# Attention's first head: rows 0 to 3 are scored ahead of the second turn, and the second turn, the values and the third turn move behind them

## The chip, the cores and the metric

The kernel runs on one core of a Trainium2 chip. A core has five engines with an instruction queue each, which run in order and wait for each other through semaphores: TensorE (PE in the rows; its weight loads are PEld), VectorE (DVE), ScalarE (ACT), GpSimd (POOL) and SyncE (SP), which here only issues DMAs. The matmul results lie in PSUM, everything else on the core in SBUF, inputs and outputs in HBM. The metric is the device time of one execution in microseconds.

## The reference

One layer of a hybrid decoder for a prompt of 2048 tokens and, beside it, for 8 sequences that decode one token each against 4096 cached ones. What matters here is the prompt's forgetting attention, 8 heads of 64:

```python
def fox_prompt(q, k, v, logf):
    c = jnp.cumsum(logf, axis=1)
    ...
    def block(args):
        qi, cqi, bi = args
        s = jnp.einsum('bqhd,bkhd->bhqk', qi, k).astype(jnp.float32) * scale
        s = s + cqi[..., :, None] - ck[:, :, None, :]
        qpos = bi * Q_BLOCK + jnp.arange(Q_BLOCK)
        mask = kpos[None, :] <= qpos[:, None]
        p = jax.nn.softmax(jnp.where(mask, s, -jnp.inf), axis=-1)
        return jnp.einsum('bhqk,bkhd->bqhd', p.astype(v.dtype), v)
```

Beside it stand a gated convolution, a cross-attention of 4 heads over 256 memory tokens, and for the 8 decoding sequences an attention over cached pages of keys and values. A joint output projection and a gated feed-forward follow.

## The kernel before

The program is a chain of stages with a barrier between them: all projections (to about 536 us), attention (539 to about 1128 us), the output projection, the feed-forward. Matmuls work on pairs of numbers, a high part and a low part (`q_hi` and `q_lo`, `k_stacked` with both parts of k, `v_stacked` with both parts of v), which together carry float32.

Attention (`attend`) is laid out in slots. `attention_phases` gives for each phase a list of units (one unit: a block of 128 keys against a chunk of 512 queries) and a list of items, each with the slot of its phase behind which it stands. Every engine's program walks through the slots and writes down its share of each item, so the slots set the order on every engine, and nothing else does: an engine doesn't skip a step that waits. The first phase has no units, only items of head 0, placed by `START_AT` and `first_items`; it is called the opening below. The items are these:

- `Turn(0, "kq", j)`: 4 tiles of 128 rows, k and q side by side, are transposed on TensorE (`turn_in`, L1380) into one of three banks of `ps_turned`; ScalarE takes the high parts out (k at L1492, q at L1494 and L1495 for the first turn, at L1497 for the others), VectorE the low parts (L1577, L1580). q's high part has to stand in both halves of the partitions. For j = 0 ScalarE writes it twice; for the other turns it issues a DMA that copies it (L1499), and TensorE waits for that copy ahead of the scores of the four rows that it holds. j = 0, 1 and 2 are called the first, second and third turn here; the second holds rows 4 to 7, the third rows 8 to 11. (A row is a block of 128 queries.)
- `Piece(0, (i,), p0, p1, last)`: row i of queries against up to 1024 keys. TensorE scores it into one of two buffers of `ps_scores` (`score`, L1398, L1399, and L1401 for the causal mask), VectorE adds the decay, writes it out and takes its minimum (`lows`, L1566, two instructions), which frees the buffer. Two slots later ScalarE takes the exponential (`exps`, L1466).
- `SplitV(0)`: the values' high part on ScalarE (L1513), the low part on VectorE (L1593).

Then the units begin: TensorE turns a block of probabilities (L1424), ScalarE copies its high part (L1485), VectorE makes the low part (L1601), and three slots later TensorE multiplies it with the values. A chunk that is complete is copied (L1478), turned back, divided by VectorE (L1612) and stored by SP (L1260).

In two other places the engines do the decoding sequences' work meanwhile. ScalarE takes the exponentials of their scores in slots 1 and 2 (L1515 to L1519). GpSimd multiplies the cached value pages by them, four pages to a group, 64 groups (L1333, then additions, L1340 to L1346); SP loads each group (L1193) at a slot of its own (`page_slot`: the first three at slot 0, the fourth at 21, the fifth at 26 and then one every 5.5 slots), in the same queue in which it stores finished chunks and loads the next heads' keys, queries and values (L144 to L150). Behind the last pages GpSimd computes four blocks of the convolution (L1310 to L1318), which SP stores (L1235).

Of the kernel before, what the change touches and what calls it, by code (L numbers as in the profile page):

```python
# [932 lines left out]
Turn = namedtuple("Turn", "head side j")  # L933
SplitV = namedtuple("SplitV", "head")
# [12 lines left out]
def fox_pieces(head, rows):  # L947

    out = []
    for i in rows:  # L950
        w = (i + 1) * P
        out += [Piece(head, (i,), p0, min(w, p0 + 1024), p0 + 1024 >= w) for p0 in range(0, w, 1024)]
    return out
# [2 lines left out]
FIRST_AT = (0, 1, 3, 3, 5, 5, 6, 6, 7)  # L956
SECOND_AT = (0, 1, 2, 3, 4, 5, 7, 7)
THIRD_AT = (1, 1, 2, 3, 3, 4, 5, 7, 8, 8, 10, 14)
START_AT = (1, 2, 4, 4, 4, 4, 7, 8, 9, 9, 10, 10)
MEMORY_LEAD_AT = (1, 2, 2, 3, 4, 5, 6, 7, 11, 13)  # L960
MEMORY_AT = (0, 1, 1, 2, 3, 4, 4, 5, 6, 8)

# [15 lines left out]

def first_items():

    return [Turn(0, "kq", 0), Turn(0, "kq", 1)] + fox_pieces(0, range(0, 3)) + [SplitV(0)] + fox_pieces(0, range(3, 5)) + [Turn(0, "kq", 2)] + fox_pieces(0, range(5, 8))


def at_slots(slots, items):

    assert len(slots) == len(items)
    return list(zip(slots, items))


def attention_phases():  # L990

    heads = FH + MH
    phases = [([], at_slots(START_AT, first_items()))]
    for h in range(heads):
        units = [Unit(h, ch, j) for ch in range(NT // QCH) for j in range(unit_keys(h, ch))]
        if not is_fox(h):
            phases.append((units, at_slots(MEMORY_AT, memory_items(h + 1)) if h + 1 < heads else []))
            continue
        split = [[u for u in units if u.ch in chunks] for chunks in ((0, 1), (2,), (3,))]
        middle = fox_pieces(h, range(8, 11)) + [Turn(h, "kq", 3)] + fox_pieces(h, range(11, 12))  # L1000
        phases.append((split[0], at_slots(FIRST_AT, middle)))
        phases.append((split[1], at_slots(SECOND_AT, fox_pieces(h, range(3 * QCH, 4 * QCH)))))
        phases.append((split[2], at_slots(THIRD_AT if is_fox(h + 1) else MEMORY_LEAD_AT, lead_items(h + 1))))
    return phases
# [2406 lines left out]
```

How the kernel before makes its waits and increments, by code:

```python
def fill_constants(pool, c, causal, s):  # L105
    pool.memset(c.ident[:], 0.0).then_inc(s.const_filled, 1)
    pool.memset(causal[:], 0.0).then_inc(s.const_filled, 1)
    pool.memset(c.page_before, 1.0).then_inc(s.const_filled, 1)
    pool.memset(c.seq_of_page[:], 0.0).then_inc(s.const_filled, 1)
    pool.memset(c.ones[:], 1.0).then_inc(s.const_filled, 1)
    pool.memset(c.minus_half[:], -0.5).then_inc(s.const_filled, 1)
    pool.wait_ge(s.const_filled, 6)
    pool.affine_select(out=c.ident[:], in_=c.ident[:], compare_op=ALU.not_equal, fill=1.0, base=0,
                       pattern=[[-1, P]], channel_multiplier=1).then_inc(s.const_shaped, 1)
    pool.affine_select(out=causal[:], in_=causal[:], compare_op=ALU.is_ge, fill=NEG, base=0,
                       pattern=[[-1, P]], channel_multiplier=1).then_inc(s.const_shaped, 1)
    pool.affine_select(out=c.page_before, in_=c.page_before, compare_op=ALU.is_gt, fill=0.0,
                       base=0, pattern=[[1, P]], channel_multiplier=-1).then_inc(s.const_shaped, 1)
# [2 lines left out]
def finish_constants(dve, c, causal, s):  # L124
    dve.wait_ge(s.const_shaped, 3)
    dve.tensor_copy(c.ident_r[:], c.ident[:])
    dve.tensor_copy(c.causal_r[:], causal[:])
    dve.tensor_copy(c.fold[0:HD, :], c.ident[0:HD, 0:HD])
# [265 lines left out]
                def load_item(item):  # L395
                    if item >= RAWS:
                        sp.wait_ge(*lo_done(item - RAWS))
                    d0 = 2 * (item % 4)
```

## Time and profile before

| | |
|---|---|
| median of 3 runs | 2714.48 us (2714.26 to 2715.02) |
| profiled execution, its time | 2716.81 us |
| its span in the trace | 2715.1 us |
| TensorE's mean granted clock | 0.987 |

The profile shows one execution. Its span runs from the first instruction to the last; the execution's own time has some 1.7 us around that. Times in rows are microseconds from the span's start. A number in square brackets at the end of a timeline's row is how long the engine idled ahead of it, and what ended that ("issue": nothing that the trace has as an instruction of an engine). In a table of stretches each row has the stretch, its length, the busy time of TensorE, its weight loads, VectorE, ScalarE and GpSimd in that order (with the number of instructions), the granted clock, the busy share of the DMA engines and GB/s. A granted clock of 1.00 is TensorE's upper level, 2.4 GHz, and 0.50 the lower, 1.2 GHz.

### The profile page before, as it was taken

The numbers are of one execution on the slowest core, as the hardware profiler recorded it, in microseconds if no ns is written. First come the engines' busy times: TensorE is split into PE (matmuls) and PEld (weight loads), VectorE is DVE, ScalarE is ACT, GpSimd is POOL, SyncE is SP. The second block draws the span as 40 slices with busy tenths as digits, with TensorE's granted clock in tenths as the row PEclk, the third lists the DMA queues.
The fourth block names the chain that finished last, engine by engine and source line by source line (L and its number), as shares of the span: only waits on it lengthen the run. The fifth ranks groups of instructions, "written<-read, shape, count | busy, mean of one in ns | idle before, by whom it ended". The sixth has DMA issues, their size and how long they took to land. (4 is left out here: it accounts for less than half of the span.)

```text
span 2715.1 us, 42362 instructions
## 1 busy us (share of the span) xinstructions
PE 2602.8 (96%) x14706; PEld 2355.7 (87%) x14706; DVE 1788.4 (66%) x2317; ACT 1255.0 (46%) x2238; POOL 1712.1 (63%) x1002
## 2 busy tenths in 40 slices
PE   8999999989999998899989999999999999999998
PEld 7999898977787787787889999999999997888887
DVE  5356688488888888632376767776776674454564
ACT  4222321277777778743454444444444442222343
POOL 3486688589999999665646765677666660222232
PEclk9999999989999999999999999999999999999999
DMA  6588898666667667775635343544345546755564
GB/s 206 176 259 253 266 289 292 178 179 186 182 170 194 181 184 192 230 256 195 198 108 175 115 133 106 178 119 133 115 124 149 154 109 203 240 172 181 186 222 139
DMA packets 471718, 497.17 MB, mean 183 GB/s; under 512 B 173179, under 2 KB 360566, under 8 KB 470474
## 3 DMA queue, kind: packets, MB, share of 16 engines
q1 hardware_dynamic: 450722, 468.96, 57.4%
q10 hardware_dynamic: 20496, 24.45, 2.6%
q8 instruction: 118, 1.93, 0.3%
q0 software_dynamic: 288, 1.05, 0.1%
q14 instruction: 94, 0.77, 0.1%
HBM read 397.06 MB, written 94.16 MB: 181 GB/s over the span
## 5 line engine op out<-in xcount | busy, mean ns | idle before, releaser
L2878 PE MATMUL ps_gate_up<-h_hi,w_hi 128*128 128x344 f32 (+1 forms) x1584 | 509.0, 321 | 15.4 <-ACT stock L2652 13.1
L2879 PE MATMUL ps_gate_up<-h_lo,w_hi 128*128 128x344 f32 (+1 forms) x1584 | 506.9, 320 | 0.0
L2880 PE MATMUL ps_gate_up<-h_hi,w_lo 128*128 128x344 f32 (+1 forms) x1584 | 504.3, 318 | 0.0
L2878 PEld LDWEIGHTS ps_gate_up<-h_hi,w_hi 128*128 128x128 f32 x1584 | 298.7, 189 | 18.7 <-DVE h_lo L2734 11.4
L2880 PEld LDWEIGHTS ps_gate_up<-h_hi,w_lo 128*128 128x128 f32 x1584 | 300.4, 190 | 0.0
L2879 PEld LDWEIGHTS ps_gate_up<-h_lo,w_hi 128*128 128x128 f32 x1584 | 299.0, 189 | 0.0
L881 PE MATMUL ps_proj<-w_hi,h_lo 128*128 128x428 f32 (+1 forms) x800 | 284.4, 356 | 0.0
L2719 DVE TENSOR_TENSOR w_lo<-stock,w_hi 128x2048 fp32r<-128x2048 f32 x64 | 154.7, 2418 | 161.7 <-ACT w_hi L2610 161.7
L3072 POOL TENSOR_TENSOR stock<-common 128x512 f32<-128x512 f32 x55 | 84.2, 1538 | 265.9 <-DMA common<-in_w_down 265.7
L1601 DVE TENSOR_TENSOR split_halves<-ps_turned,split_halves 128x512 fp32r<-128x512 f32 (+1 forms) x352 | 210.6, 615 | 62.2 <-ACT split_halves L1485 59.8
L3274 PE MATMUL ps_down<-wd_hi,split_halves 128*128 128x512 f32 x616 | 241.3, 392 | 6.1 <-DVE wd_lo L3182 6.1
L3275 PE MATMUL ps_down<-wd_lo,split_halves 128*128 128x512 f32 x616 | 240.6, 391 | 0.0
L3276 PE MATMUL ps_down<-wd_hi,act_lo 128*128 128x512 f32 x616 | 240.5, 390 | 0.0
L1485 ACT ACTIVATE split_halves<-ps_turned 128x512 fp32r<-128x512 f32 (+1 forms) x352 | 186.3, 540 | 108.3 <-PE ps_turned L1424 94.4
L2564 POOL TENSOR_TENSOR stock<-common 128x512 f32<-128x512 f32 x64 | 103.8, 1622 | 191.0 <-DVE w_lo L2719 191.0
L3120 ACT ACTIVATE split_halves<-stock 128x768 fp32r<-128x768 f32 (+2 forms) x114 | 83.2, 776 | 294.6 <-PE ps_down L3276 288.1
L1424 PE MATMUL ps_turned<-ident,probs 128*128 128x128 f32 x1216 | 194.4, 277 | 16.3 <-DVE split_halves L1601 10.5
L3198 DVE TENSOR_TENSOR acc<-acc,ps_down 128x512 f32<-128x512 f32 x96 | 62.4, 685 | 203.2 <-PE ps_down L3276 203.2
L1424 PEld LDWEIGHTS ps_turned<-ident,probs 128*128 128x128 f32 x1216 | 144.1, 141 | 60.0 <-DVE split_halves L1601 24.0
L528 POOL TENSOR_TENSOR stock<-stock,q_row 128x2048 f32<-128x2048 f32 x32 | 158.5, 4963 | 29.9 <-DMA stock<-in_cache_k 29.9
L730 DVE TENSOR_REDUCE part_scores<-stock 128x32 f32<-128x2048 f32 x48 | 109.5, 2284 | 92.5 <-POOL stock L528 91.8
L1333 POOL TENSOR_TENSOR common<-common,lead 128x2048 f32<-128x2048 f32 x43 | 156.1, 3630 | 18.9 <-DMA common<-in_cache_v 18.9
(408 smaller groups left out, 7225.2 us busy)
## 6 DMA issues: line engine op xcount, KB each, us to landing
stock<-in_cache_k SPq DMA_DIRECT2D x192, 256.0 KB, 3.5
common<-in_cache_v SPq DMA_DIRECT2D x172, 256.0 KB, 3.1
stock<-act_combined SPq DMA_DIRECT2D x56, 704.0 KB, 4.3
common<-in_w_gate SPq DMA_DIRECT2D x33, 1024.0 KB, 5.4
common<-in_w_up SPq DMA_DIRECT2D x33, 1024.0 KB, 6.2
common<-in_w_down SPq DMA_DIRECT2D x44, 512.0 KB, 6.0
page_v<-in_cache_v SPq DMA_DIRECT2D x84, 256.0 KB, 3.0
common<-in_w_in SPq DMA_DIRECT2D x44, 428.0 KB, 4.7
```

The source lines that it names most:

```text
L528: pool.tensor_tensor(part, part, query, ALU.mult).then_inc(s.pool_done, 1)
L881: mm = pe.matmul(ps[:, bank, 0:w], a_lo, w_hi[:, d, :], start=False, stop=(j == 3 and d == 1))
L1333: pool.tensor_tensor(part.rearrange("p a (h d) -> p a h d", d=HD), part.rearrange("p a (h d) -> p a h d", d=HD), weights.unsqueeze(3).to_b ...
L1424: turned = pe.transpose(out[:, r * P:(r + 1) * P], probs(u.head, QCH * u.ch + r, u.j * P, (u.j + 1) * P), c.ident[:])
L1485: act.activation(a.p_hi[:, m % PARTS, r0 * P:], ps_t[:, bank_of["unit", m], r0 * P:], ACT.Copy).then_inc(s.t_hi, 1)
L1601: dve.tensor_tensor(a.p_lo[:, m % PARTS, r0 * P:], ps_t[:, bank_of["unit", m], r0 * P:], a.p_hi[:, m % PARTS, r0 * P:].bitcast(F32), ALU.s ...
L2878: pe.matmul(acc, a_hi, h_hi[:, d, :], start=d == 0 and name not in ADDS, stop=False, skip_group_check=name in ADDS)
L2879: pe.matmul(acc, a_hi, h_lo[:, d, :], start=False, stop=False, skip_group_check=name in ADDS)
L2880: mm = pe.matmul(acc, a_lo, h_hi[:, d, :], start=False, stop=d == H - 1, skip_group_check=name in ADDS)
L3274: pe.matmul(out, a_hi[:, n % 2, j, :], w_hi[:, slot, :], start=first, stop=False)
L3275: pe.matmul(out, a_hi[:, n % 2, j, :], w_lo[:, slot, :], start=False, stop=False)
L3276: mm = pe.matmul(out, a_lo[:, n % 2, j, :], w_hi[:, slot, :], start=False, stop=end)
```

## The change

Two tables change: which item of the opening stands in which order, and its slot. Before, the first two turns come together, then rows 0 to 2, the values, rows 3 and 4, the third turn, rows 5 to 7. After, the first turn is followed by rows 0 to 3, then come the second turn, rows 4 and 5, the values, row 6, the third turn and row 7. The last item stands in slot 10 as before, so the units begin in slot 14 as before.

```diff
-START_AT = (1, 2, 4, 4, 4, 4, 7, 8, 9, 9, 10, 10)
+START_AT = (1, 2, 2, 3, 3, 4, 6, 6, 7, 8, 9, 10)
...
-    return [Turn(0, "kq", 0), Turn(0, "kq", 1)] + fox_pieces(0, range(0, 3)) + [SplitV(0)] + fox_pieces(0, range(3, 5)) + [Turn(0, "kq", 2)] + fox_pieces(0, range(5, 8))
+    return [Turn(0, "kq", 0)] + fox_pieces(0, range(0, 4)) + [Turn(0, "kq", 1)] + fox_pieces(0, range(4, 6)) + [SplitV(0)] + fox_pieces(0, range(6, 7)) + [Turn(0, "kq", 2)] + fox_pieces(0, range(7, 8))
```

On TensorE, the second turn (the second four of the eight transposes of L1380 at the opening's start) goes behind row 3 (the row whose matmuls have 512 columns and the mask):

```order
 L1399 MATMUL ps_scores<-k_stacked,q_lo 128x512
 L1401 MATMUL ps_scores<-causal_r,ident_r 128x128
+L1380 MATMUL ps_turned<-ident,stock 128x128 x4
 L1398 MATMUL ps_scores<-k_stacked,q_hi 128x512
 L1399 MATMUL ps_scores<-k_stacked,q_lo 128x512
```

Before, nothing stood between rows 3 and 4; the two rows behind the turn are the first of row 4.

On ScalarE, at the opening's start, the second turn's two activations and its copy (L1499) go behind the decode exponentials (L1517 to L1519), and the values' split (L1513) leaves the place ahead of the exponentials of rows 0 to 2 (L1466):

```order
 L1515 ACTIVATE lead<-lead 128x256
-L1492 ACTIVATE k_stacked<-ps_turned 64x512
-L1497 ACTIVATE q_hi<-ps_turned 64x512
-L1499 DMA q_hi<-q_hi 64x512
 L1517 ACTIVATE lead<-lead 128x1792
 L1518 ACTIVATE mem_scores<-mem_scores 128x64
 L1519 ACTIVATE lead<-lead 8x8
-L1513 ACTIVATE v_stacked<-stock 128x16x64
+L1492 ACTIVATE k_stacked<-ps_turned 64x512
+L1497 ACTIVATE q_hi<-ps_turned 64x512
+L1499 DMA q_hi<-q_hi 64x512
 L1466 ACTIVATE probs,row_sums<-probs,low 128x128
```

The copy is still one of the first things that ScalarE does with the second turn, but the turn itself reaches it later.

On VectorE, the values' low part (L1593) stood behind the minimum of row 2 and now stands behind that of row 5 (the rows' number of columns tells them apart: row i has 128 times i + 1), and the third turn's two splits go behind row 6:

```order
+L1566 ISA probs,low<-ps_scores,stock 128x768
+L1566 ISA low 128x1
 L1593 TENSOR_TENSOR v_stacked<-stock,v_stacked 128x16x64
-L1566 ISA probs,low<-ps_scores,stock 128x512
-L1566 ISA low 128x1
-L1566 ISA probs,low<-ps_scores,stock 128x640
-L1566 ISA low 128x1
-L1577 TENSOR_TENSOR k_stacked<-ps_turned,k_stacked 64x512
-L1580 SCALAR_TENSOR_TENSOR q_lo<-ps_turned,q_hi 64x512
-L1566 ISA probs,low<-ps_scores,stock 128x768
-L1566 ISA low 128x1
```

The order of GpSimd and of SP is the same as before, row for row.

## Rows read from the trace of the kernel before

**Rows 1.** The page, part 1: busy time of each engine, share, instructions:

```profile
PE 2602.8 (96%) x14706; PEld 2355.7 (87%) x14706; DVE 1788.4 (66%) x2317; ACT 1255.0 (46%) x2238; POOL 1712.1 (63%) x1002
```

**Rows 2.** Busy us per engine in stretches; then granted clock, DMA share:

```profile
551.00:556.00 5.00, 4.57 (x14) 3.94 (x14) 4.47 (x10) 3.85 (x8) 5.00 (x2) 0.50 0.84 265
564.00:568.00 4.00, 4.00 (x18) 3.54 (x17) 2.27 (x7) 1.99 (x3) 3.84 (x3) 0.67 1.24 221
600.00:1090.00 490.00, 457.50 (x2932) 382.79 (x2933) 426.22 (x812) 376.11 (x755) 478.86 (x173) 1.00 0.67 181
```

**Rows 3.** GpSimd's waits, 540 to 1130 us: total, times, longest:

```profile
POOL common L1333 <- DMA common<-in_cache_v: 18.9, 4, 12.3
```

**Rows 4.** Timelines of GpSimd, SP, ScalarE: start us, duration us, engine, line:

```profile
582.89 3.63 POOL L1333 TENSOR_TENSOR common<-common,lead 128x2048 f32<-128x2048 f32 x1 [4.41 <-DMA common<-in_cache_v]
...
575.58 0.37 SPq L1260 DMA_DIRECT2D fox<-o_out  x1
576.71 3.64 SPq L1193 DMA_DIRECT2D common<-in_cache_v  x4
...
1123.45 0.33 SPq L1235 DMA_DIRECT2D conv<-page_v  x1
...
1126.04 0.42 ACT L1454 ACTIVATE probs<-lead 128x256 f32<-128x256 f32 x1 [4.12 <-DMA lead<-mem]
```

**Rows 5.** Timelines of ScalarE and VectorE at the opening's end:

```profile
558.02 1.15 ACT L1466 ACTIVATE probs<-probs,low 128x1024 f32<-128x1024 f32 x1 [0.77 <-DVE low L1566]
...
559.92 0.69 DVE L1601 TENSOR_TENSOR split_halves<-ps_turned,split_halves 128x512 fp32r<-128x512 f32 x1 [1.93 <-ACT split_halves L1485]
```

**Rows 6.** Timeline of TensorE in the opening:

```profile
542.89 0.41 PE L1401 MATMUL ps_scores<-causal_r,ident_r 128*128 128x128 f32 x1
...
543.64 0.31 PE L1401 MATMUL ps_scores<-causal_r,ident_r 128*128 128x128 f32 x1
545.88 0.66 PE L1398 MATMUL ps_scores<-k_stacked,q_hi 128*128 128x384 f32 x1 [1.93 <-DVE low L1566]
...
547.72 0.31 PE L1401 MATMUL ps_scores<-causal_r,ident_r 128*128 128x128 f32 x1
548.49 0.76 PE L1398 MATMUL ps_scores<-k_stacked,q_hi 128*128 128x512 f32 x1 [0.46 <-issue]
...
549.79 0.41 PE L1401 MATMUL ps_scores<-causal_r,ident_r 128*128 128x128 f32 x1
550.01 1.07 PE L1380 MATMUL ps_turned<-ident,stock 128*128 128x128 f32 x4
```

**Rows 7.** Timeline of VectorE in the opening:

```profile
545.43 0.29 DVE L1566 CUSTOM_DVE_ANT_0 probs<-ps_scores,stock 128x128 f32<-128x128 f32 x1
...
548.12 2.63 DVE L1593 TENSOR_TENSOR v_stacked<-stock,v_stacked 128x1024 fp32r<-128x1024 f32 x1 [0.56 <-ACT v_stacked L1513]
...
551.29 0.81 DVE L1566 CUSTOM_DVE_ANT_0 probs<-ps_scores,stock 128x640 f32<-128x640 f32 x1
...
552.14 0.68 DVE L1577 TENSOR_TENSOR k_stacked<-ps_turned,k_stacked 64x512 fp32r<-64x512 f32 x1
...
553.56 0.96 DVE L1566 CUSTOM_DVE_ANT_0 probs<-ps_scores,stock 128x768 f32<-128x768 f32 x1
...
554.98 1.09 DVE L1566 CUSTOM_DVE_ANT_0 probs<-ps_scores,stock 128x896 f32<-128x896 f32 x1 [0.45 <-PE ps_scores L1401]
...
556.75 1.23 DVE L1566 CUSTOM_DVE_ANT_0 probs<-ps_scores,stock 128x1024 f32<-128x1024 f32 x1 [0.68 <-PE ps_scores L1401]
```

**Rows 8.** Timeline of ScalarE's DMA issues in the opening:

```profile
544.62 0.53 ACTq L1499 DMA_DIRECT2D q_hi<-q_hi  x1
...
552.36 0.49 ACTq L1499 DMA_DIRECT2D q_hi<-q_hi  x1
```

**Rows 9.** All copies of q_hi (landing), all values' splits (ns min/median/max):

```profile
DMA to landing us min/median/max: 2.2/3.8/6.3
...
L1593 DVE TENSOR_TENSOR v_stacked<-stock,v_stacked x12: 590/2271/4491, 548.1 to 1098.5; 128x1024 fp32r<-128x1024 f32 x8, 128x128 fp32r<-128x128 f32 x4
```

## Prediction

> **What bounds the kernel now.** The page's busy times come first: TensorE is busy for 96% of the span [rows 1]. That is an average over five stages, so the table by stretches comes next. Attention's steady part, 600 to 1090 us, is a stage where GpSimd is busy for 478.86 of 490 us while TensorE has 32 us free [rows 2]: GpSimd weighs the cached value pages there, without a break. The list of waits tells what GpSimd ever waited for: 18.9 us for pages, 12.3 of it at the start, before any page is there [rows 3]. One of the later waits matters here. At 578.5 GpSimd has used up its first four page groups and idles 4.41 us; the fifth group's load is issued by SP at 576.71, behind the store of the first finished chunk of head 0 at 575.58, for which SP waited [rows 4]. At the other end of attention SP stores a convolution block at 1123.45, as soon as GpSimd has made it, and only then loads the last rows, for which ScalarE waits 4.12 us until 1126.04 [rows 4]. So the end of attention hangs on GpSimd, GpSimd's work has no gaps to speak of, and its one early gap ends when head 0's first chunk is done. A microsecond gained or lost before that chunk should be there at the end.
>
> The chunk in turn hangs on the opening, 539 to 558 us, where no engine is full. The last link there: ScalarE's exponential of row 7 starts at 558.02, after 0.77 us of waiting for VectorE's minimum of that row; VectorE then idles 1.93 us until ScalarE, behind that exponential, has copied the first turned block at 559.92 [rows 5]. I therefore ask one thing of the change: when does VectorE end the minimum of row 7? Before, it is 556.75 + 1.23 = 557.98 [rows 7].
>
> **The change, step by step.** No instruction is added or removed; the first turn and everything ahead of row 0 stay.
>
> *Second turn behind row 3.* Row 0 is scored at 542.89 + 0.41 = 543.30 as before [rows 6]. VectorE now takes its minimum at once, 0.29 us plus its read-out, and hands back the score buffer for row 2. Before, TensorE waited 1.93 us for that, until 545.88, because VectorE was splitting the second turn [rows 6]. TensorE leaves row 1 at 543.64 + 0.11, and row 2 can start at about 543.8. Rows 2 and 3 took from 545.88 to 547.72 + 0.11, 1.95 us [rows 6], so the second turn starts at about 545.75. So far the change gains: row 3 is scored about 2 us earlier.
>
> *Its copy.* Every turn but the first ends in a DMA that ScalarE issues, which copies the 64 upper rows of q_hi to the lower ones; scores of rows 4 to 7 wait for the second turn's copy. The third turn shows what it takes: turn at 550.01, copy issued at 552.36, 2.35 us [rows 6, 8]. So the second turn's copy is issued at 545.75 + 2.35 = 548.10. Before, it was issued at 544.62 [rows 8], and row 4's first matmul came at 548.49, 3.87 us later, after an idle time that no engine ended [rows 6]. I read that as the wait for the copy: it was already the last thing that row 4 waited for, covered by all but 0.46 us. Now row 4 starts at 548.10 + 3.87 = 551.97, **3.48 us later**. Its cover, the scoring of rows 0 to 3, now stands ahead of the turn and not behind it. All copies of this kind landed between 2.2 and 6.3 us, median 3.8 [rows 9]; value pages are being loaded then as before (the DMA engines are 0.84 busy at 551 to 556 [rows 2]), so I take 3.87 and keep 2.2 and 6.3 for the range.
>
> The Trainium skill's page "DMA: Bandwidth & Descriptors" (Anatomy of one DMA) fits a transfer as 2.0 us plus its bytes over 436 GB/s, for GpSimd's path. This copy moves 128 KB, so by it the estimate is 2.3 us, row 4 would start at 550.4 and the sum below would be some 1.5 us smaller; the one seen here took 3.87, and the measurement decides. The same page (Queues, rings and completion order) has each DMA engine switch between queues packet by packet, which would fit a copy that is slow beside page loads.
>
> *Values behind row 5.* Before, VectorE split the values at 548.12 for 2.63 us, while TensorE scored row 4: half covered. Now that split stands between the minima of rows 5 and 6, where VectorE is the last link. From row 4's start, with durations from [rows 6, 7]: scored after 549.79 + 0.41 - 548.49 = 1.71, at 553.68; minimum of row 4 0.81, to 554.5; row 5 starts 1.52 behind row 4 and is scored at 555.2; its minimum, 0.96, ends at 556.2; values 2.63, to 558.85; row 6 1.09, to 559.95; third turn's two splits 553.56 - 552.14 = 1.42, to 561.4; row 7 1.23, to **562.6**. TensorE is ahead of this from row 6 on. Against 557.98 that is **4.6 us later**: 3.48 from the copy and some 1.1 from the values. The values' split took 2.27 us (median) to 4.49 elsewhere [rows 9], so this term lies between -0.4 and +1.9 of what I took.
>
> *Third turn and its copy.* TensorE starts it at about 556.7 (row 6 at 555.0 plus a 1.71 like row 4's), its copy is issued at 559.05 and lands at 562.9. Row 8 needs it. Its first piece has 2048 columns to stream where row 4 has 1408, so at row 4's pace it takes some 2.2 us and is scored at 565.1. VectorE reaches it behind the first block's split, 559.92 + 4.6 + 0.69 = 565.2. So this copy is covered, with nothing to spare at the low clock and about 1 us at the high one. If it takes 6.3 us, add up to 2.
>
> *The decode exponentials* move ahead of the second turn on ScalarE; nothing waits for them soon, since GpSimd's first product waits for its pages [rows 3].
>
> *After the opening.* Exponential of row 7, first block, first chunk, store, fifth page group each follow the other, so the 4.6 us should go on to GpSimd's gap and from there to the end. The clock may give some back: TensorE was granted 0.50 at 551 to 556, then full, and 0.67 at 564 to 568 [rows 2]. The last is a fall to the lower level for about two thirds of 4 us, which costs some 1.3 us against the full level, behind the idle time ahead of row 8's and 9's pieces. With other gaps it may fall elsewhere, or be as long: between 0 and -1.3, I take -0.4. **Sum: 4.6 - 0.4 = +4.2 us.** On the profiled execution's 2716.81 that is 2721.0; the runs' median is 2.33 lower, so 2714.48 + 4.2 = 2718.7. Changes under 0.2%, 5.4 us, are about what this measurement can't tell from none.
>
> **Rivals.**
> - *The third turn's copy is late too* (slower by over 0.2%). SP's order has the next head's keys and queries, in pieces of 64 numbers, right behind the fourth page group, so about then. If it takes over about 5 us, row 8 becomes the last link instead of row 7, or if the values' split is near 4.49 us, the sum passes 5.4: 4.6 + 1 to 2 gives +5.5 to +6.6, 2720 to 2721. For it: copies up to 6.3 us. Against: the pages, which the first copy met as well, are nearly all in by then. 0.20.
> - *Short copy.* With 2.2 us row 4 starts at 550.3, and the sum is 4.2 - 1.7 = +2.5; together with a clock that stays up, +1.2: 2715.7 to 2717. For it: a copy of 2.2 us is in the trace. Against: pages are loading. 0.16.
> - *Faster.* The wait that I read as the copy's was something else. Then row 4 starts when VectorE has split the second turn: copy issue 548.10 plus some 0.8, 548.9, only 0.4 later than before. The values still cost 1.1; with the clock's 1.3 back the end is at +0.2, and if the values' split hides in the time that VectorE now has, -0.9: 2713.6. It decides below a copy of 0.8 us. 0.04.
> - *Absorbed.* GpSimd's gap could be closed by something other than the chunk's store, or later slack could swallow the delay: 0 to +1. Against: its load is issued right behind that store. 0.07.
>
> **How the numbers follow.** The forecast as worked out, +2.9 to +5.4, has 0.53. The range from +0.9 to +6.4 us, 2715.4 to 2720.9, leaves out most of the absorbed and faster cases and the far end of the late copy, not over 0.2. Slower by over 0.2% is the late copy, 0.20, and a little of the forecast's own tail, 0.02; faster by over 0.2% has no mechanism here that reaches 5.4 us, 0.02 for what I don't see; the rest, 0.76, is within.
>
> **What would show it.** In the changed kernel's trace: row 2's first matmul near 543.8 without the 1.93 us wait; the second copy issued near 548.1; TensorE idle for some 5 us ahead of row 4, which starts near 552; values between rows 5 and 6; row 7's minimum ending near 562.6; SP's first store near 579.8 and GpSimd's gap 8 to 9 us instead of 4.41. The prediction is wrong if row 4 starts before 550, if GpSimd's gap doesn't grow, or if the end of attention moves by another amount than that gap.

## The result, and the profile after

| | before | after |
|---|---|---|
| median of 8 runs each | 2714.75 us (2709.7 to 2716.29) | 2721.18 us (2715.88 to 2722.75) |
| ratio, 95% interval | | 1.0021 [1.0012, 1.003], +5.7 us [3.3, 8.1] |
| profiled execution, its time | 2716.81 us | 2720.34 us |
| TensorE's mean granted clock | 0.987 | 0.984 |

(The ratio times 2714.48 gives the microseconds.) The change makes the kernel slower, by about what was the limit of "no change". The forecast was +4.2 us and 2718.7. The ratio's +5.7 us lies within the forecast's range (+0.9 to +6.4) and its interval holds +4.2; the median of the 8 runs alone, 2721.18, lies 0.3 us above the upper end of 2720.9.

The page, part 1, answers to [rows 1]. TensorE's share of the span is the same; the loss can't be seen there.

```profile
PE 2605.8 (96%) x14706; PEld 2359.8 (87%) x14706; DVE 1802.8 (66%) x2317; ACT 1252.7 (46%) x2238; POOL 1706.5 (63%) x1002
```

TensorE's timeline in the opening, beside [rows 6]. Row 2 now follows row 1 at once (the 1.93 us wait is gone), the second turn comes at 545.60, and then TensorE stands still for 5.20 us ahead of row 4 and for 4.29 us ahead of row 8. "Issue" is the wait for a copy of q_hi, as the experiments will show; at row 8 the trace names the copy itself.

```profile
543.65 0.66 PE L1398 MATMUL ps_scores<-k_stacked,q_hi 128*128 128x384 f32 x1
...
545.60 1.05 PE L1380 MATMUL ps_turned<-ident,stock 128*128 128x128 f32 x4
551.85 0.77 PE L1398 MATMUL ps_scores<-k_stacked,q_hi 128*128 128x512 f32 x1 [5.20 <-issue]
...
556.08 0.60 PE L1380 MATMUL ps_turned<-ident,stock 128*128 128x128 f32 x4
...
562.40 0.77 PE L1398 MATMUL ps_scores<-k_stacked,q_hi 128*128 128x512 f32 x1 [4.29 <-DMA q_hi<-q_hi]
```

VectorE's timeline, beside [rows 5, 7]: the start of the opening (538.84), the values between rows 5 and 6, row 7's minimum, which ends at 560.94 + 1.23 = 562.17, and the first block's split. Row 8's first piece is there when that split is done (564.71), so the second stop of TensorE costs VectorE nothing.

```profile
538.84 1.76 DVE L1569 MEMSET q_lo<- 64x2048 f32 x1 [1.24 <-PEq L84]
...
555.99 2.49 DVE L1593 TENSOR_TENSOR v_stacked<-stock,v_stacked 128x1024 fp32r<-128x1024 f32 x1
...
560.94 1.23 DVE L1566 CUSTOM_DVE_ANT_0 probs<-ps_scores,stock 128x1024 f32<-128x1024 f32 x1
...
564.11 0.69 DVE L1601 TENSOR_TENSOR split_halves<-ps_turned,split_halves 128x512 fp32r<-128x512 f32 x1 [1.93 <-ACT split_halves L1485]
564.71 1.22 DVE L1566 CUSTOM_DVE_ANT_0 probs<-ps_scores,stock 128x1024 f32<-128x1024 f32 x1
```

Timelines of ScalarE's copies, of SP's first store, of GpSimd's waits and of the end of attention, beside [rows 4, 8]. GpSimd's first gap has grown from 4.41 to 7.96 us, and its end is still the page group that SP loads right behind the first store.

```profile
547.93 0.53 ACTq L1499 DMA_DIRECT2D q_hi<-q_hi  x1
...
558.40 0.50 ACTq L1499 DMA_DIRECT2D q_hi<-q_hi  x1
...
578.26 0.37 SPq L1260 DMA_DIRECT2D fox<-o_out  x1
579.39 3.65 SPq L1193 DMA_DIRECT2D common<-in_cache_v  x4
...
585.70 3.63 POOL L1333 TENSOR_TENSOR common<-common,lead 128x2048 f32<-128x2048 f32 x1 [7.96 <-DMA common<-in_cache_v]
...
1127.67 0.42 ACT L1454 ACTIVATE probs<-lead 128x256 f32<-128x256 f32 x1 [4.12 <-DMA lead<-mem]
```

Table of stretches, columns as in [rows 2]: here TensorE's granted clock is 0.57 and 0.79 about row 8, where before it was 0.67 at 564 to 568.

```profile
562.00:564.00 2.00, 1.60 (x4) 1.34 (x5) 0.17 (x2) 1.77 (x3) 2.00 (x1) 0.57 1.33 231
564.00:568.00 4.00, 3.98 (x23) 3.38 (x22) 3.80 (x9) 2.41 (x6) 3.84 (x3) 0.79 1.35 218
```

The stage before attention differs by some microseconds between executions of one kernel, so traces are compared from the opening's start (VectorE's MEMSET of q_lo). Three marks are counted from it: VectorE's split of the first block ("split"), SP's first store ("store"), and ScalarE's last exponential of the 256 columns of L1454 ("end"). In the changed kernel these are 564.11, 578.26 and 1127.67 less 538.84; before, 559.92, 575.58 and 1126.04 less 539.30. "Clock there" is TensorE's mean granted clock from the split to the store. "GpSimd's start + waits" is how long behind the opening's start GpSimd began its first product, plus all that it waited for pages behind that. All traces of the study, in us:

| kernel | ratio to before | split | store | end | split to store | clock there | store to end | GpSimd's start + waits |
|---|---|---|---|---|---|---|---|---|
| before |  | 20.62 | 36.28 | 586.74 | 15.66 | 0.89 | 550.46 | 15.71 |
| before_again | 0.9992 [0.9973, 1.001] | 19.66 | 33.79 | 583.69 | 14.13 | 1.00 | 549.90 | 12.74 |
| after | 1.0021 [1.0012, 1.003] | 25.27 | 39.42 | 588.83 | 14.15 | 0.94 | 549.41 | 17.75 |
| after_again | 1.0024 [1.0013, 1.0034] | 25.60 | 39.76 | 590.70 | 14.16 | 0.95 | 550.94 | 19.49 |
| two_writes | 1.0019 [1.0008, 1.0029] | 23.39 | 40.17 | 590.26 | 16.78 | 0.76 | 550.09 | 19.07 |
| values_in_wait | 1.0023 [1.0014, 1.0032] | 23.89 | 42.37 | 592.28 | 18.48 | 0.83 | 549.91 | 21.19 |
| no_copies | 1.0019 [1.0003, 1.0035] | 23.03 | 38.75 | 588.39 | 15.72 | 0.89 | 549.64 | 17.32 |
| pages_early | 1.0018 [1.0008, 1.0029] | 25.60 | 41.52 | 591.55 | 15.92 | 0.82 | 550.03 | 20.46 |
| less_gpsimd | 1.0006 [0.9993, 1.002] | 25.36 | 39.51 | 585.06 | 14.15 | 0.97 | 545.55 | 18.43 |
| hold | 1.0034 [1.0018, 1.005] | 25.67 | 42.44 | 592.35 | 16.77 | 0.77 | 549.91 | 21.33 |
| values_alone | 1.0 [0.9986, 1.0015] | 21.66 | 37.37 | 586.62 | 15.71 | 0.89 | 549.25 | 15.67 |
| before_two_writes | 0.9995 [0.9979, 1.001] | 19.83 | 36.61 | 586.15 | 16.78 | 0.80 | 549.54 | 15.15 |
| values_last | 1.0007 [0.9992, 1.0023] | 20.37 | 34.52 | 584.40 | 14.15 | 1.00 | 549.88 | 13.30 |
| values_last_two_writes | 1.0004 [0.9994, 1.0014] | 20.07 | 34.22 | 584.93 | 14.15 | 1.00 | 550.71 | 13.89 |

Three things stand out. From the store to the end it is 549.25 to 550.94 us in all of them but less_gpsimd, whatever happened before. The end less GpSimd's start and waits is closer still, 570.95 to 571.21 us in the same 13 traces: what GpSimd waits for pages, it is late by at the end. And from the split to the store the time goes with the granted clock, in either order of the opening: 14.13 to 14.16 us at 0.94 to 1.00, 15.66 to 15.72 at 0.89, 15.92 at 0.82, 16.77 and 16.78 at 0.76 to 0.80. Only values_in_wait, 18.48 at 0.83, stands apart; a late copy comes into it there (below). The work in the stretch is the same (75 matmul records of TensorE, 30 of VectorE), as the tables of stretches show for the two traces of before:

```profile
559.92:575.58 15.66, 13.68 (x75) 11.44 (x75) 13.60 (x30) 10.70 (x19) 15.43 (x6) 0.89 0.67 139
```

```profile
557.77:571.90 14.13, 12.08 (x75) 10.01 (x75) 13.59 (x30) 10.69 (x19) 13.97 (x5) 1.00 0.83 165
```

### The profile page after: what moved, and what is told of

Its sections match the earlier page's. It is cut to its first block and busy times, and to the rows that moved or that the text cites. A ratio compares the mean times of both kernels' runs of the same rounds, so it can differ in the third digit from the quotient of the medians.

```text
span 2718.6 us, 42362 instructions
## 1 busy us (share of the span) xinstructions
PE 2605.8 (96%) x14706; PEld 2359.8 (87%) x14706; DVE 1802.8 (66%) x2317; ACT 1252.7 (46%) x2238; POOL 1706.5 (63%) x1002
## 3 DMA queue, kind: packets, MB, share of 16 engines
q8 instruction: 118, 1.93, 0.3%
## 5 line engine op out<-in xcount | busy, mean ns | idle before, releaser
L528 POOL TENSOR_TENSOR stock<-stock,q_row 128x2048 f32<-128x2048 f32 x32 | 152.8, 4781 | 38.6 <-DMA stock<-in_cache_k 38.5
L1398 PE MATMUL ps_scores<-k_stacked,q_hi 128*128 128x512 f32 (+3 forms) x384 | 147.5, 390 | 21.3 <-DVE q_lo L1580 10.4
```

## The experiments

**Chance.** Both kernels once more, unchanged.

> The changed kernel once more. In its first trace the first block's split on VectorE comes 25.57 us behind the first turn's start (before: 20.92), GpSimd's gap is 7.96 us, attention is 2.1 us longer, and another 2.2 us are lost at the start of the last stage, where the clock was at its lower level for longer. If these 2.2 us belong to the change, they are there again; if they are a matter of when the clock falls, they differ. Opening: 25.5 again by either. Time: 2.5 to 6 us over before.

> The kernel before, unchanged, in one more profiled execution. It is the measure of chance for everything that is read from single traces: how far row 4, the first block's split, the first store, GpSimd's gap and the length of attention differ when nothing is changed. Theory (the change lengthens attention, because GpSimd's gap ends later): attention, counted from the opening's start to the last loads of ScalarE, comes out within 1 us of the first trace's 586.7 us, the first store within 1 us of 36.28 us, GpSimd's waits behind its first product sum to about 9 us, and row 4 waits again by no more than 1 us. Rival (the +2.1 and +4.0 us of the two traces of the changed kernel are chance, and the ratio comes from elsewhere): attention takes 588.5 us or more here too. Ratio 1.000 within its interval by both.

The changed kernel waits again, 5.23 us ahead of row 4. Two traces each give 586.74 and 583.69 us to the end before, 588.83 and 590.70 after: a single pair can differ by 2.1 or by 7.0 us, their means by 4.6. Behind the end the rest of the span took 1590.9 and 1590.0 us in the changed kernel, 1589.1 and 1588.7 before, but anything from 1588.5 to 1590.7 in the five other traces with the changed opening; so some of the first expectation's 2.2 us are there again, but the traces don't tie them to the change. The rival of the second expectation (588.5 or more without a change) falls. Its theory missed in three numbers, the first store by 2.49 us (1 was allowed), the end by 3.05, and GpSimd's waits behind its first product, which sum to 6.1 us (1.98, 2.66, 1.28 and 0.22) where about 9 were expected. The clock is what differs most in those microseconds: 0.79 before, 1.00 here, at 560 to 568 (tables of stretches: before, then before_again).

```profile
560.00:568.00 8.00, 6.43 (x28) 5.64 (x29) 6.19 (x15) 4.17 (x8) 7.84 (x4) 0.79 1.11 232
```

```profile
560.00:568.00 8.00, 7.85 (x52) 6.91 (x52) 7.52 (x18) 6.27 (x11) 7.84 (x4) 1.00 1.19 216
```

**Without the second turn's copy.** The changed kernel; ScalarE writes both halves, as in the first turn, and rows 4 to 7 wait for no copy (the code below shifts later lines by two).

```diff
-                        pe.wait_ge(q_copied[item.rows[-1] // QCH - 1], 16 * (item.head + 1))
+                        third = item.rows[-1] // QCH - 1
+                        if third or item.head:
+                            pe.wait_ge(q_copied[third], 16 * (item.head + (third > 0)))
...
-                                if item.j == 0:
+                                if item.j == 0 or (item.head, item.j) == (0, 1):
```

> The changed kernel, but ScalarE writes the second turn's q_hi to both halves itself, so rows 4 to 7 wait for no copy. If the wait for the copy is 3.5 us of the opening's delay: row 4 starts 10.8 us behind the first turn's start and not 13.3, the first block's split comes near 23.1 and not 25.6, the time is 1.5 to 3 us under the changed kernel's. If something else ended that idle time, row 4 starts at 13.3 as before and the time stays.

TensorE's and VectorE's timelines:

```profile
545.12 1.06 PE L1380 MATMUL ps_turned<-ident,stock 128*128 128x128 f32 x4
548.81 0.50 PE L1400 MATMUL ps_scores<-k_stacked,q_hi 128*128 128x512 f32 x1 [2.63 <-DVE q_lo L1582]
...
552.34 4.13 DVE L1595 TENSOR_TENSOR v_stacked<-stock,v_stacked 128x1024 fp32r<-128x1024 f32 x1
```

The long wait was the copy: row 4 starts 3.69 us behind the turn (6.25 in the changed kernel) and now waits for VectorE's low part of q. But 2.63 us of idle time stay, the turn's own way through ScalarE and VectorE. From the opening's start row 4 comes 2.9 us earlier (10.10 against 13.01), the split only 1.9, as the values took 4.13 us this time (2.49 in the changed kernel). The expected gain of 1.5 to 3 us in time isn't there: the ratio (1.0019) can't be told from the change's own, and in this trace the store came even later: the clock was at its lower level through 560 to 568.

```profile
560.00:568.00 8.00, 6.34 (x23) 5.07 (x22) 4.96 (x14) 4.13 (x8) 7.84 (x4) 0.50 1.11 225
```

**Without either copy.** As above, for the third turn too (`item.head == 0 and item.j <= 2`).

> The changed kernel with the second and the third turn's q_hi of head 0 written to both halves by ScalarE, so that no row of the opening and no first piece of rows 8 to 11 waits for a copy. Theory (the delay is the copy's wait ahead of row 4 and the values behind row 5, and behind them the third copy's wait ahead of row 8): row 4 starts about 10.4 us behind the first turn instead of 13.3 us, the first block's split comes about 23 us behind the opening's start (25.3 in the changed kernel), row 8 waits for VectorE or for nothing, the first store comes 1.5 to 2.5 us earlier than the changed kernel's 39.4 to 39.8 us, and half of the loss is gone: ratio 1.0008 to 1.0015. Rival (the clock takes it back, as it did with one copy gone): the first store at 39.5 us or later, ratio 1.002 as for the change itself.

The split comes 2.2 us earlier than in the changed kernel, the store 0.7 to 1.0 us, less than the theory wanted, and the ratio of 1.0019, with its wide interval, decides between nothing here. TensorE still waits 2.63 us ahead of row 4, for VectorE's low part of q, as it does in the run without one copy. So copies are only part of what this order costs; against before's two traces the split is still 2.4 to 3.4 us late. Of that 0.9 us are there at row 4 (10.09 from the opening's start against 9.19), the rest behind it, where the values' split took 3.14 us.

**The values alone.** The kernel before; only the values go behind row 5.

```diff
-START_AT = (1, 2, 4, 4, 4, 4, 7, 8, 9, 9, 10, 10)
+START_AT = (1, 2, 4, 4, 4, 7, 8, 9, 9, 9, 10, 10)
...
-    return [Turn(0, "kq", 0), Turn(0, "kq", 1)] + fox_pieces(0, range(0, 3)) + [SplitV(0)] + fox_pieces(0, range(3, 5)) + [Turn(0, "kq", 2)] + fox_pieces(0, range(5, 8))
+    return [Turn(0, "kq", 0), Turn(0, "kq", 1)] + fox_pieces(0, range(0, 5)) + [Turn(0, "kq", 2)] + fox_pieces(0, range(5, 6)) + [SplitV(0)] + fox_pieces(0, range(6, 8))
```

> The kernel before with one half of the change alone: the values' split behind row 5, the two first turns where they were. Theory (the prediction's own term): rows 2 to 5 come up to 2.6 us earlier on VectorE, but the values then stand between the minima of rows 5 and 6, where VectorE is the last link, so that row 7's minimum ends 1.1 us later than before and the first block's split comes about 21.7 us behind the opening's start instead of 20.62; ratio 1.0004, 1.1 us. Rival 1 (VectorE has as much to do in either order, and the values hide as well there): 20.6 and no difference. Rival 2 (the values also push the third turn's copy and so row 8): first store over 1.5 us later than before's 36.28 us, ratio 1.001.

The split came at 21.66, as the theory said, 1.04 us behind the first trace of before and 2.0 behind the second. Whether the time itself moves by 1.1 us can't be told, as the ratio's interval reaches from -3.8 to +4.1 us.

**The values in the wait.** The changed kernel, values directly behind the second turn.

```diff
-START_AT = (1, 2, 2, 3, 3, 4, 6, 6, 7, 8, 9, 10)
+START_AT = (1, 2, 2, 3, 3, 4, 4, 6, 6, 8, 9, 10)
...
-    return [Turn(0, "kq", 0)] + fox_pieces(0, range(0, 4)) + [Turn(0, "kq", 1)] + fox_pieces(0, range(4, 6)) + [SplitV(0)] + fox_pieces(0, range(6, 7)) + [Turn(0, "kq", 2)] + fox_pieces(0, range(7, 8))
+    return [Turn(0, "kq", 0)] + fox_pieces(0, range(0, 4)) + [Turn(0, "kq", 1)] + [SplitV(0)] + fox_pieces(0, range(4, 6)) + fox_pieces(0, range(6, 7)) + [Turn(0, "kq", 2)] + fox_pieces(0, range(7, 8))
```

> The changed kernel, but the values are split directly behind the second turn, in the time in which VectorE has nothing to do but wait for row 4. If the values' place behind row 5 is the second term: row 4 starts at 13.3 as in the changed kernel, the first block's split comes 2 to 2.5 us earlier, near 23.3, and the time is 1.5 to 2.5 us under the changed kernel's. If VectorE isn't the last link there, the first block's split stays near 25.6.

The split came 1.4 us earlier than in the changed kernel, where 2 to 2.5 were expected, the store 2.95 us later, and the ratio (1.0023) stays at the change's. Timelines of SP, ScalarE, TensorE and VectorE, then the DMA issues of 559 to 567:

```profile
558.89 0.44 SPq L144 DMA_DIRECT2D stock<-out_proj  x1
...
559.16 0.53 ACTq L1499 DMA_DIRECT2D q_hi<-q_hi  x1
...
565.95 0.77 PE L1398 MATMUL ps_scores<-k_stacked,q_hi 128*128 128x512 f32 x1 [7.29 <-issue]
...
568.04 1.22 DVE L1566 CUSTOM_DVE_ANT_0 probs<-ps_scores,stock 128x1024 f32<-128x1024 f32 x1 [4.21 <-PE ps_scores L1399]
```

```profile
stock<-out_proj SPq DMA_DIRECT2D x3, 512.0 KB, 8.0
q_hi<-q_hi ACTq DMA_DIRECT2D x1, 128.0 KB, 6.7
```

The third turn's copy was issued 0.27 us behind SP's first load of the next head, which is in pieces of 256 bytes, and took 6.7 us; in the changed kernel it was issued 0.59 us ahead of that load (558.40 against 558.99) and took 3.9. VectorE waited 4.21 us for row 8. This is the prediction's rival of the late third copy, seen once.

**The delay by itself.** The kernel before; VectorE repeats row 7's minimum four times.

```diff
...
+                    for again in range(4 if (piece.head, i) == (0, 7) else 0):
+                        dve.tensor_tensor_reduce(probs(piece.head, i, piece.p0, piece.p1), ps_s[:, p % 2, 0:piece.p1 - piece.p0],
+                                                 a.neg_cum[:, piece.p0:piece.p1], -1.0, start, ALU.add, ALU.min, low).then_inc(s.hold, 1)
+                        dve.wait_ge(s.hold, again + 1)
```

> The kernel before, in its own order, but VectorE takes the minimum of row 7 five times instead of once (the same values are written again). This holds the opening's last link back by four times 1.2 to 1.3 us, 4.8 to 5.2 us, and changes nothing else: no copy, no values, no turn stands elsewhere. Theory (a delay of row 7's minimum goes through the first block, the first chunk's store and GpSimd's gap to the end of attention): the first block's split comes about 25 us behind the opening's start, the first store 38.7 to 41 us, attention 589 to 591.5 us, and the time is 1.0016 to 1.0020 of the kernel before, as with the change. Rival (the loss of the change comes from something that follows its other steps, the third turn's copy or the clock, or is swallowed behind the opening): ratio 1.0005 or less.

VectorE's timeline: the first and the last of the five minima, and the split.

```profile
556.11 1.23 DVE L1567 CUSTOM_DVE_ANT_0 probs<-ps_scores,stock 128x1024 f32<-128x1024 f32 x1
...
561.18 1.22 DVE L1570 CUSTOM_DVE_ANT_0 probs<-ps_scores,stock 128x1024 f32<-128x1024 f32 x1
...
564.34 0.69 DVE L1605 TENSOR_TENSOR split_halves<-ps_turned,split_halves 128x512 fp32r<-128x512 f32 x1 [1.93 <-ACT split_halves L1485]
```

561.18 less 556.11 is 5.07 us of delay. With no copy, turn or values moved, split (25.67), GpSimd's gap (10.08 us) and time behave as with the change: the rival falls. The store (42.44) and the end (592.35) came 1.4 and 0.9 us behind the theory's range, and the cost is +9.2 us [4.9, 13.6] by the ratio of 7 runs; the theory's 1.0016 to 1.0020 reaches just into the low end of that interval (1.0018 to 1.005). The clock was at 0.50 from 564 to 572 here (table of stretches), so that delay and clock add up in this trace.

```profile
564.00:572.00 8.00, 6.16 (x21) 5.24 (x22) 5.47 (x13) 3.19 (x7) 7.84 (x4) 0.50 0.63 110
```

**GpSimd's gap closed.** The changed kernel, the fifth to the eighth page group loaded three slots earlier.

> The changed kernel, but SP loads page groups 5 to 8 three slots earlier, ahead of the stores of finished chunks. If GpSimd's gap carries the opening's delay to the end of attention: the gap of 7.96 us closes to under 1 us and attention ends 3 to 8 us earlier, as far as the chain of the other engines lets it; the time is under before's. If the end hangs on the chain of TensorE, VectorE and ScalarE alone, the gap closes and the time stays at the changed kernel's.

The gap is down to 1.29 us, and others come later: GpSimd's waits sum to 13.66 us, where the changed kernel's two traces have 11.29 and 12.71. Attention isn't shorter. GpSimd's timeline, its waits up to 655 us:

```profile
587.96 3.63 POOL L1333 TENSOR_TENSOR page_v<-page_v,lead 128x2048 f32<-128x2048 f32 x1 [1.29 <-DMA page_v<-in_cache_v]
...
598.43 3.62 POOL L1333 TENSOR_TENSOR common<-common,lead 128x2048 f32<-128x2048 f32 x1 [1.88 <-DMA common<-in_cache_v]
...
622.25 3.63 POOL L1333 TENSOR_TENSOR page_v<-page_v,lead 128x2048 f32<-128x2048 f32 x1 [4.55 <-DMA page_v<-in_cache_v]
...
651.33 3.63 POOL L1333 TENSOR_TENSOR page_v<-page_v,lead 128x2048 f32<-128x2048 f32 x1 [5.94 <-DMA page_v<-in_cache_v]
```

In the first microseconds of attention the pages come at SP's slots, and SP's slots come when the other engines finish chunks. A gap that is closed there only moves to a later load. The time stays, as the second of the two expectations said, but that doesn't show its reason, the chain of the other engines alone: the end still follows GpSimd, 571.09 us after its start and waits are taken off, as in the other traces.

**Less work for GpSimd.** The changed kernel; two taps of the convolution's three are left out of the multiplications in the four blocks that GpSimd computes in attention.

```diff
-                    pool.tensor_tensor(left, left, right, ALU.mult).then_inc(s.conv_step, 1)
+                    pool.tensor_tensor(left[:, 2], left[:, 2], right[:, 2], ALU.mult).then_inc(s.conv_step, 1)
...
-                    pool.tensor_tensor(left, left, conv_w, ALU.mult).then_inc(s.conv_step, 1)
+                    pool.tensor_tensor(left[:, 2], left[:, 2], conv_w[:, 2], ALU.mult).then_inc(s.conv_step, 1)
```

> The changed kernel with less work on GpSimd behind the pages: in the four blocks of the convolution that it computes the two multiplications cover one of the three taps (256 columns instead of 768), so that 4 x 2 x 1.1 us = 8.8 us of GpSimd's work are left out. This tells whether GpSimd alone carries the delay from the first chunk to the end of attention, as the prediction said. Theory (GpSimd is the bound there): the end of attention comes 4 to 8.8 us earlier against the first store (549.3 to 550.9 us in the traces so far, so 541 to 546), until another engine's chain ends last; ratio against the kernel before 0.999 to 1.000. Rival (TensorE's chain, which also begins with the first chunk, ends within 1 to 2 us of GpSimd's, at 1123.96 against 1125.13 us in the changed kernel's trace): attention comes at most 2 us earlier, 548 to 550, and the ratio stays at 1.0015 to 1.0024.

With 8.8 us less to do on GpSimd the end comes 545.55 us behind the store, 3.7 to 5.4 us earlier than everywhere else, and GpSimd then waits for ScalarE, which waits for TensorE's last chunks (timelines of GpSimd and ScalarE):

```profile
1114.83 0.60 ACT L1478 ACTIVATE stock<-ps_out 128x512 f32<-128x512 f32 x1 [2.18 <-PE ps_out L1414]
...
1116.40 0.42 ACT L1454 ACTIVATE probs<-lead 128x256 f32<-128x256 f32 x1
...
1117.00 0.19 POOL L1356 TENSOR_SCALAR small_early<-small_early 128x1 f32<-128x1 f32 x1 [4.30 <-ACT probs L1454]
```

So in the changed kernel GpSimd does end last, but TensorE's chain ends only some 4 to 5 us ahead of it. The ratio of 1.0006 [0.9993, 1.002] fits that, but alone it doesn't exclude the rival's 1.0015.

**Looking for a better opening.** The kernel before without the second turn's copy (the edit of two_writes); with the values behind row 7; with both.

> The kernel before with the second turn's q_hi written to both halves by ScalarE, so that rows 4 to 7 wait for no copy. Theory (row 4 waited for the copy by 0.46 us, the rest of its 3.87 us was covered): the wait ahead of row 4 is gone; ScalarE's second write (0.4 to 0.7 us in place of an issue of 0.53 us) costs nothing. The first block's split comes 0 to 0.5 us earlier than 20.62 us; ratio 0.9998 to 1.000. Rival (that idle time was something else, as the profile names no engine for it): row 4 waits as before, 0.4 to 0.5 us, with the copy gone.

> The kernel before with the values' split behind row 7, the last thing of the opening. VectorE idles there 1.93 us in every trace, while ScalarE takes the exponential of row 7 and copies the first turned block. Theory (the values cost what VectorE has no free time for where they stand; it is the last link from row 4 on): row 7's minimum ends 1 to 2 us earlier than before's 18.68 us behind the opening's start, the values take 2 to 2.6 us where 1.93 are free, and the first block's split comes 0.5 to 1.5 us earlier than 20.62; ratio 0.9995 to 0.9998. Rival 1 (without the values the rows wait for TensorE or for the copy instead): first block's split at 20.2 to 21, ratio 1.000. Rival 2 (the values take 3 us or more): 21 or later.

> As the kernel with the values' split behind row 7, and the second turn's q_hi written to both halves by ScalarE, so that row 4 waits for no copy. Theory (with the values gone from VectorE's chain the copy's wait ahead of row 4, 0.93 us when the values stood behind row 5, is the next link; with both gone TensorE and VectorE alone set the pace): first block's split 1 to 2 us earlier than before's 20.62 us, first store at 34 to 35.5 us, depending on the clock, ratio 0.9993 to 0.9996: the best that these experiments point to. Rival (ScalarE's second write holds back the second turn's split on VectorE by 0.5 us, which costs what the wait gives): no better than with the values behind row 7 alone.

Without the copy row 4 follows row 3 with no wait, so the 0.46 us of [rows 6] were the copy's; nothing more can be seen of it. With the values last, row 7's minimum ends 17.95 us behind the opening's start (554.51 less 536.56), between before's two traces (18.68 and 17.71) and not 1 to 2 us earlier, since TensorE now waits 1.09 us for the copy ahead of row 4. Rival 1 fits (split at 20.37); with the copy gone too it comes at 20.07, where 1 to 2 us under 20.62 were expected. VectorE's timeline:

```profile
553.28 1.23 DVE L1566 CUSTOM_DVE_ANT_0 probs<-ps_scores,stock 128x1024 f32<-128x1024 f32 x1 [0.40 <-PE ps_scores L1401]
...
554.43 1.90 DVE L1593 TENSOR_TENSOR v_stacked<-stock,v_stacked 128x1024 fp32r<-128x1024 f32 x1
556.93 0.69 DVE L1601 TENSOR_TENSOR split_halves<-ps_turned,split_halves 128x512 fp32r<-128x512 f32 x1 [0.60 <-ACT split_halves L1485]
```

VectorE's 1.90 us are hidden by then, but ScalarE's part of the values, 1.04 us ahead of four exponentials that follow each other without a gap, now holds back the exponential of row 7: it starts at 555.05, 0.54 us behind the minimum. None of the three differs from before by more than its interval; no version beats the kernel before.

## Why the prediction was right, and where its sizes were off

- *What bounds.* Right in its result, too simple in its reason. The end follows the first store at 549.25 to 550.94 us in 13 traces, so a delay of the first chunk is paid at the end in full, and hold showed it with no step moved to another place. GpSimd carries it, as its start and waits show: 15.71 and 12.74 us before, 17.75 and 19.49 in the changed kernel, 4.4 us more on average, where the end comes 4.6 later. But GpSimd's early gap isn't its only one (0.7 to 2.4 us each for three later ones before), and pages_early shows that up to some 650 us the other engines' chain sets when GpSimd gets pages; less_gpsimd shows that TensorE's chain ends no more than about 5 us ahead of it.
- *Second turn and copy.* Row 2 came at 543.65 (said: 543.8), the copy's issue at 547.93 (548.10), row 4 at 551.85 (551.97). From the opening's start that is 13.01 us against 9.19, +3.8 where 3.48 was the term. The reading of the unnamed idle time as the copy's wait holds in both orders. That the copy is the whole term doesn't: without it row 4 comes at 10.10 and 10.09 us (two_writes, no_copies), so 2.9 of the 3.8 us are the copy's, and 0.9 are the turn's own way. The changed kernel's two copies took 3.8 and 3.9 us. The estimate of 2.3 us from the Trainium skill's page "DMA: Bandwidth & Descriptors" (Anatomy of one DMA) disagrees with both. Near it come the 2.5 us of two_writes' copy and the 2.2 us of the copy of the fourth turn (rows 12 to 15), which lands after 2.2 or 2.3 us in all 14 traces; it is issued when the loads are done (570.49 in the trace of before, where the DMA engines are 0.20 busy at 570 to 572 and 0.13 at 572 to 574, against 0.84 at 551 to 556). That page's rule of taking turns between queues (Queues, rings and completion order) agrees in direction with the 6.7 us of the copy that was issued behind small pieces.
- *Values behind row 5.* The term was 1.1 us. Row 7's minimum ended 4.65 us later from the opening's start, so behind row 4 there came 0.8; values_alone gave 1.0 to 2.0. The 2.27 us of the term's range is a median over two shapes [rows 9]; the eight splits of 128x1024 in that trace took 1.81 to 4.49 us, 2.96 on average.
- *Third turn's copy.* "Covered, with nothing to spare": VectorE took row 8 at 564.71, as soon as it was free. (At the 1.71 us that the prediction took for row 4's 1408 columns, 2048 would need 2.5 us and not 2.2; row 8's four matmuls took 2.05.) The rival (0.20) is real but was seen only where the copy was issued behind SP's load and not ahead of it.
- *The clock.* This is the term that was mis-sized. -0.4 was taken, out of 0 to -1.3. Its far end was short: the clock fell ahead of 564 in the trace of before (0.81 at 562 to 564), and against the traces at 1.00 its 15.66 us were 1.5 too long. In the first pair the change got these 1.5 us back between split and store (14.15), but before_again also took 14.13. The mean is 15.3 over the seven traces with the two turns together and 15.1 over six with the change's order (values_in_wait left out, for its copy): the clock gives back nothing to count on, and a trace of one execution can't price it. With the means of the split, 25.5 of the four traces with the changed opening (after, after_again, pages_early, less_gpsimd) less 20.1 of the two of before, the sum would have been +5.3 us, nearer to the measured +5.7. The prediction's 4.6 leaned on a trace of before whose split was 0.5 us later than that mean.
- *Faster and absorbed.* Neither occurred: row 4 started well after 550, and GpSimd's gap grew by 3.55 us. In the first pair attention grew by 2.1 us only; the stages behind it added 1.9, and those ahead of it were 0.5 shorter. So by the prediction's last sign, the end that moves by another amount than the gap, the first pair spoke against it: GpSimd began 0.3 us earlier and its later waits were 1.2 us shorter. Over both pairs the gap grew by 4.8 and the end came 4.6 later.
- *Short copy.* It wasn't met. Its +1.2 counts the clock twice: with a clock that stays up it is 4.6 - 1.7 - 1.3 = +1.6.
- *What it missed.* The copy is not the whole price of the order. Without copies TensorE still idles 2.63 us ahead of row 4, since the turn's way over ScalarE and VectorE has nothing beside it. Before, the second turn stood directly behind the first and its way ran beside the first's and beside rows 0 and 1.

## What to carry to other kernels

A transposition that other engines have to split and a DMA has to copy is a round trip; it belongs ahead of work that doesn't need it, and saving the 1.93 us that such a turn costs the row behind it is a bad trade when the trip then stands uncovered. Where an idle time has no releaser in the trace, a kernel without the suspected DMA settles it in one run. And where one trace of the same kernel differs by 3 us from the next, compare marks inside the stage, counted from its start, and look for intervals that stay the same (here from the first store to the end) and for what the engine that ends last has waited for in all, before a few microseconds are given to a cause.

## What the runs showed of the hardware that was not expected

- The clock's level between the first block and the first store differs between executions of the same kernel: at 560 to 568 it was 0.79 in one trace of before and 1.00 in the other, and split to store took 15.66 and 14.13 us. Over 13 traces the length of that stretch goes with its mean granted clock, from 14.13 us at 1.00 to 16.78 at 0.76 (table above). A fall alone doesn't lengthen it: after_again was at 0.50 at 558 to 560, about its split, and took 14.16. What decides when the clock falls is left open.
- The same 128 KB copy between partitions, for the second and third turn, landed after 3.5 to 4.4 us in 20 of 23 cases, and after 2.5 (two_writes), 3.1 (hold) and 6.7 us (values_in_wait) in the others; for the fourth turn, with the loads done, it took 2.2 or 2.3 in all 14 traces. The 6.7 us came once; a second such trace wasn't taken.
- The values' split on VectorE, the same instruction on the same shape, took between 1.90 us (values_last) and 4.13 us (two_writes) in the opening. That GpSimd, which is busy beside it, is the reason was not tried.
